# ScalarE's order of work in the stick-breaking loop, and one ring of four PSUM banks for scores and sums

**Profile.** How to read it: one execution, slowest core, us unless ns; L and a number is a source line. 1 busy time by engine, 2 the same in 40 slices (tenths; PEclk the granted TensorE clock), 3 DMA queues, 4 the chain that set the end, 5 groups by cost and what they waited for, 6 DMA issues and landing times.

```text
span 3546.7 us, 60119 instructions; the slowest of 8 cores (3528.3 to 3546.7 us)
## 1 busy us (share of the span) xinstructions
PE 2541.8 (72%) x15344; PEld 1220.3 (34%) x15344; DVE 1437.6 (41%) x3146; ACT 2033.9 (57%) x4420; POOL 866.6 (24%) x1477
## 2 busy tenths in 40 slices
PE   4876666657665888888848766666576659888887
PEld 2432222234332333333324332232343323333333
DVE  4432222230314566666544322222303145666665
ACT  3468888857563434434234688888575634434342
POOL 2012222222331322222220122222223313222221
PEclk9999999989897999999979999999898879999999
DMA  5100000000019856666451000000000198566663
GB/s 118 42 14 1 1 2 1 1 1 2 1 40 157 101 94 91 95 89 84 60 126 43 14 1 1 1 1 1 1 2 1 39 160 106 95 93 92 89 85 65
DMA packets 211381, 178.68 MB, mean 50 GB/s; under 512 B 6000, under 2 KB 187248, under 8 KB 211056
## 3 DMA queue, kind: packets, MB, share of 16 engines
q0 software_dynamic: 195072, 119.29, 26.5%
q1 hardware_dynamic: 15984, 55.53, 4.7%
HBM read 277.30 MB, written 16.78 MB: 83 GB/s over the span
## 4 chain that ended last, share of the span: by engine, by line
PE 37%; ACT 22%; issue 16%; DVE 12%; DMA 8%; POOL 3%; ACTq 1%; another core or an unknown queue 1%; DVEq 1%; POOLq 0%; SPq 0%
PE pb L628 9%; ACT arena L735 8%; DMA arena<-w_up 5%; PE pb L617 5%; ACT arena L723 4%; ACT arena L770 4%; PE pb L498 3%; DVE arena L1008 3%; DVE arena L1009 3%; PE pb L563 3%; PE pb L474 3%; PE pb L604 2%; ACT arena L805 2%; DVE arena L832 2%; PE pb L504 2%
## 5 line engine op out<-in xcount | busy, mean ns | idle before, releaser
L617 PE MATMUL pb<-arena 128*128 128x512 bf16 x2816 | 651.9, 388 | 137.2 <-DMA arena<-w_up 128.9
L832 DVE TENSOR_TENSOR arena<-arena 128x512 bf16<-128x512 bf16 (+6 forms) x972 | 303.7, 331 | 866.0 <-PE pb L505 437.0
L498 PE MATMUL pb<-arena,cbf_sb 128*128 128x512 bf16 (+3 forms) x640 | 224.3, 350 | 356.1 <-ACT arena L735 250.0
L617 PEld LDWEIGHTS pb<-arena 128*128 128x128 bf16 x2816 | 270.8, 99 | 516.1 <-issue 229.4
L728 ACT ACTIVATE arena<-arena 128x512 bf16<-128x512 f32 (+3 forms) x640 | 363.0, 567 | 132.8 <-ACT arena L723 114.6
L770 ACT ACTIVATE arena<-pb 128x512 bf16<-128x512 f32 (+3 forms) x640 | 317.8, 533 | 115.8 <-PE pb L577 64.3
L628 PE MATMUL pb<-arena 128*128 128x512 bf16 x1408 | 325.6, 395 | 54.8 <-POOL arena L1112 54.8
L805 ACT ACTIVATE arena<-pb,cw_sb 128x512 f32<-128x512 f32 x352 | 266.1, 774 | 163.2 <-PE pb L617 155.8
L723 ACT ACTIVATE arena<-pb 128x512 f32<-128x512 f32 (+3 forms) x640 | 337.1, 527 | 1.8 <-PE pb L491 1.5
L735 ACT ACTIVATE arena<-pb 128x512 bf16<-128x512 f32 (+3 forms) x640 | 330.2, 516 | 3.5 <-PE pb L505 3.3
L1106 POOL DMA_DIRECT2D arena<-w_up x176 | 164.6, 939 | 588.3 <-PE pb L617 582.9
(11 more groups left out here) (121 smaller groups left out, 3407.8 us busy)
## 6 DMA issues: line engine op xcount, KB each, us to landing
arena<-w_up POOLq DMA_DIRECT2D x176, 512.0 KB, 6.7
arena<-x SPq DMA_DIRECT2D x64, 512.0 KB, 4.9
out<-arena SPq DMA_DIRECT2D x32, 512.0 KB, 2.9
arena<-w_down POOLq DMA_DIRECT2D x22, 512.0 KB, 42.1
arena<-w_in POOLq DMA_DIRECT2D x16, 552.0 KB, 23.0
arena<-w_out POOLq DMA_DIRECT2D x16, 256.0 KB, 19.0
arena<-w_uq POOLq DMA_DIRECT2D x6, 192.0 KB, 4.1
arena<-g_mix SPq DMA_DIRECT2D x2, 512.0 KB, 5.4
```

Source lines behind the costliest of these rows:

```text
L498: pe.matmul(p[:, 0:n], lhsT=ntri, rhs=spt[:, 0:n], start=True, stop=False)
L617: ins = pe.matmul(p[:], lhsT=wup[gg % 3][:, kc, part * 128:(part + 1) * 128], rhs=h2T[:, kc, :], start=(kc == 0), stop=(kc == 7))
L832: return dve.tensor_tensor(out=out, in0=a, in1=b_, op=op)
```

**Timings so far.**

| what | value |
|---|---|
| median of 3 runs | 3545.55 us (3544.38 to 3587.26) |
| profiled execution: time, span of its slowest core | 3548.28 us, 3546.7 us |
| TensorE busy | 2541.8 us (72%) |
| ScalarE busy | 2033.9 us (57%) |
| VectorE busy | 1437.6 us (41%) |
| GpSimd busy | 866.6 us (24%) |
| chain that ended last, by engine | TensorE 37%, ScalarE 22%, issue 16%, VectorE 12%, DMA 8% |
| its largest lines in the stick-breaking loop | L735 (exp of the sum) 8%, L723 (exp z) 4% |

**Reference program.**

```python
z = jnp.einsum('bqhd,bkhd->bhqk', qb, kb, preferred_element_type=jnp.float32) * scale
visible = s_idx < t_idx
log_beta = jax.nn.log_sigmoid(z)
log_keep = jnp.where(visible, jax.nn.log_sigmoid(-z), 0.0)
tail = lax.cumsum(log_keep, axis=3, reverse=True) - log_keep
a = jnp.where(visible, jnp.exp(log_beta + tail), 0.0)
outs.append(jnp.einsum('bhqk,bkhd->bqhd', a.astype(v.dtype), vb))
```

**Modification.** ScalarE's tick was exp z of piece p, ln of piece p, exp of the sum of piece p-2. It becomes exp z of piece p, ln of piece p-1, exp of the sum of piece p-2. The mask on GpSimd moves with the ln. A piece's scores stay in their PSUM bank, one of a ring of four, until its sum is accumulated onto them there; the third matmul, which made z a second time, is left out. ScalarE has one more wait, on its own ln of piece p-3, before exp z.

```diff
@@ -225,9 +225,9 @@
                 qkv += 1
         for s0, s1, s2, s3, s4 in sb_ticks():
             if s0 is not None:
-                bk.use((b, "z", s0), s0 % 2)
+                bk.use((b, "z", s0), s0 % 4)
             if s2 is not None:
-                bk.use((b, "c", s2), 2 + s2 % 2)
+                bk.use((b, "c", s2), s2 % 4)
             if s4 is not None and s4 % NP == 0:
                 for i in range(n_ob):
                     bk.use((b, "o", s4 // NP, i), (4 if (s4 // NP) % 2 == 0 else 6) + i)
@@ -488,21 +488,22 @@
                     if s0 is not None:
                         h, (kb, c, lo, hi) = s0 // NP, PCS[s0 % NP]
                         p = fill((b, "z", s0))
-                        pe.matmul(p[:, 0:hi - lo], lhsT=KTz[:, h, kb * 128:(kb + 1) * 128], rhs=QT[:, h // 2, lo:hi], start=True, stop=True).then_inc(full[s0 % 2])
+                        pe.matmul(p[:, 0:hi - lo], lhsT=KTz[:, h, kb * 128:(kb + 1) * 128], rhs=QT[:, h // 2, lo:hi], start=True, stop=True).then_inc(full[s0 % 4])
                     if s2 is not None:
                         h, (kb, c, lo, hi) = s2 // NP, PCS[s2 % NP]
                         n = hi - lo
                         p = fill((b, "c", s2))
                         spt = sp_sb[s2 % 3]
                         wait_sp(pe, b, s2)
-                        pe.matmul(p[:, 0:n], lhsT=ntri, rhs=spt[:, 0:n], start=True, stop=False)
-                        if n > 128 or not DIAG[s2 % NP]:
+                        two = n > 128 or not DIAG[s2 % NP]
+                        ins = pe.matmul(p[:, 0:n], lhsT=ntri, rhs=spt[:, 0:n], start=False, stop=not two, skip_group_check=True)
+                        if two:
                             pe.wait_ge(d_lkz, b * 8 + h + 1)
                             need = lks_need[s2 % NP]
                             if need:
                                 pe.wait_ge(d_lks, (b * 8 + h) * NLKS + need)
-                            pe.matmul(p[:, 0:n], lhsT=nones, rhs=LKSb[h % 2][:, lo:hi], start=False, stop=False)
-                        pe.matmul(p[:, 0:n], lhsT=KTz[:, h, kb * 128:(kb + 1) * 128], rhs=QT[:, h // 2, lo:hi], start=False, stop=True).then_inc(full[2 + s2 % 2])
+                            ins = pe.matmul(p[:, 0:n], lhsT=nones, rhs=LKSb[h % 2][:, lo:hi], start=False, stop=True, skip_group_check=True)
+                        ins.then_inc(full[s2 % 4])
                     if s4 is not None:
                         h, idx = divmod(s4, NP)
                         kb, c, lo, hi = PCS[idx]
@@ -716,23 +717,27 @@
 
                 for s0, s1, s2, s3, s4 in sb_ticks():
                     if s1 is not None:
-                        idx = s1 % NP
-                        kb, c, lo, hi = PCS[idx]
+                        kb, c, lo, hi = PCS[s1 % NP]
                         n = hi - lo
                         p = is_full(act, (b, "z", s1))
-                        act.activation(out=e_sb[s1 % 3][:, 0:n], in_=p[:, 0:n], func=AF.Exp).then_inc(free[s1 % 2])
-                        is_taken(act, (b, "z", s1))
                         if s1 >= 3:
-                            is_full(act, (b, "c", s1 - 3))
-                            act.wait_ge(d_lks, (b * 8 + (s1 - 3) // NP) * NLKS + lks_no[(s1 - 3) % NP])
-                        act.activation(out=sp_sb[s1 % 3][:, 0:n], in_=e_sb[s1 % 3][:, 0:n], func=AF.Ln, bias=1.0).then_inc(d_sp)
+                            act.wait_ge(d_sp, b * NSB + s1 - 2)
+                        act.activation(out=e_sb[s1 % 3][:, 0:n], in_=p[:, 0:n], func=AF.Exp).then_inc(free[at[(b, "z", s1)][0]])
+                    if s2 is not None:
+                        kb, c, lo, hi = PCS[s2 % NP]
+                        n = hi - lo
+                        is_taken(act, (b, "z", s2))
+                        if s2 >= 3:
+                            is_full(act, (b, "c", s2 - 3))
+                            act.wait_ge(d_lks, (b * 8 + (s2 - 3) // NP) * NLKS + lks_no[(s2 - 3) % NP])
+                        act.activation(out=sp_sb[s2 % 3][:, 0:n], in_=e_sb[s2 % 3][:, 0:n], func=AF.Ln, bias=1.0).then_inc(d_sp)
                     if s3 is not None:
                         kb, c, lo, hi = PCS[s3 % NP]
                         n = hi - lo
                         k = acol(b, 0, s3)
                         p = is_full(act, (b, "c", s3))
                         wait_av(act, k - 3)
-                        act.activation(out=a_sb[k % 3][:, 0:n], in_=p[:, 0:n], func=AF.Exp).then_inc(free[2 + s3 % 2])
+                        act.activation(out=a_sb[k % 3][:, 0:n], in_=p[:, 0:n], func=AF.Exp).then_inc(free[s3 % 4])
                     if s4 is not None and s4 % NP == NP - 1:
                         h = s4 // NP
                         key = (b, "o", h, 0)
@@ -1060,9 +1065,9 @@
                             is_full(pool, (b, "c", (h - 1) * NP - 1))
                             pool.wait_ge(d_lks, (b * 8 + h - 1) * NLKS)
                         pool.memset(LKSb[h % 2], 0.0).then_inc(d_lkz)
-                    if s1 is not None and DIAG[s1 % NP]:
-                        pool.wait_ge(d_sp, b * NSB + s1 + 1)
-                        pool.tensor_tensor(out=sp_sb[s1 % 3][:, 0:128], in0=sp_sb[s1 % 3][:, 0:128], in1=mstrict, op=ALU.mult).then_inc(d_spm)
+                    if s2 is not None and DIAG[s2 % NP]:
+                        pool.wait_ge(d_sp, b * NSB + s2 + 1)
+                        pool.tensor_tensor(out=sp_sb[s2 % 3][:, 0:128], in0=sp_sb[s2 % 3][:, 0:128], in1=mstrict, op=ALU.mult).then_inc(d_spm)
                     if s3 is not None and DIAG[s3 % NP]:
                         k = acol(b, 0, s3)
                         is_taken(pool, (b, "c", s3))
```

**Estimate beforehand.** The prediction took ScalarE to bound the stick-breaking loop: 192 us gained, about 55 us given back, net near 135 us with the rest unchanged. It forecast 3410 us, between 3355 and 3480.

**Outcome.** Faster: a run takes 4.0% less time than it did.

| | before | change |
|---|---|---|
| median | 3544.97 us (3542.68 to 3587.26) | 3404.23 us (3397.8 to 3462.92) |
| ratio to before | 1 | 0.9599, 95% interval 0.9577 to 0.9621 |
| span of the profiled execution's slowest core | 3546.7 us (core 3) | 3403.3 us (core 5) |

The account below looks back on a forecast made before the run.

Parts of the forecast that it names:

- The main cause: ScalarE's stick-breaking loop: the ln waits for the exp z just ahead, costing about 0.30 us of a 1.81 us tick.
- The gross gain: ScalarE's loop: 0.30 us saved per piece over 640 pieces, 192 us, all on the path that sets the end.
- What is given back: Shorter way from ln to second exp: stalls at most of 256 diagonal pieces and at 16 head starts, about 55 us.
- a clock at half: Rival: TensorE, with less work, gets half its clock in the loop; kernel near 3620 us; chance of slower 0.04.
- The matmul left out: TensorE's loop: off the path that sets the end; leaving it out shortens TensorE's tick and keeps the slack.

**Why the prediction was right, and the two terms it missed.**

**The main cause.** The kernel went from 3544.97 to 3404.23 us, ratio 0.9599 (0.9577 to 0.9621), because ScalarE, which bounds the stick-breaking loop, no longer waits for its own exp before the ln that reads it. With the new order alone, on the old banks and with all three matmuls, the kernel took 3432.09 us (ratio 0.9664); with the ring and the two matmuls alone it took 3555.36 us (ratio 1.0005, 0.9986 to 1.0025). The 132.8 us that ScalarE stood idle before the ln in both loops are 0.0 after the change.

In what follows a head is the time from one head's output copy to the next, a mean over eight cores; a core computes 16 heads of 40 pieces each. The clock is TensorE's granted clock in the heads, as a share of 2.4 GHz.

**The gross gain: right.** The forecast read 0.30 us per piece, wait and lost overlap together, and made 0.30 x 640 = 192 us of it. A run of the change without the mask on sp, in which ScalarE's idle time before its two exps is 11 us instead of 39, had heads of 52.92 us at full clock, where the kernel before had 64.98: 12.06 us per head of 40 pieces, 0.30 us per piece, 193 us in 16 heads. Reading the starts was what made the size right: the idle time by itself, 132.8 us, would have given too little, since a waiting instruction also loses the 0.1 us by which independent ones overlap.

**What is given back: right in sum, by luck, and half right in kind.** The forecast was about 55 us, all by the shorter way from ln to second exp: 0.1 to 0.2 us at most diagonal pieces, and 1 to 2 us at each head start. Measured: a head is 8.87 us shorter instead of 12.06, so 51 us are given back. The way did shorten (from the start of a piece's ln to that of its second exp 1.89 us instead of 3.83, the median of 640 pieces on the slowest core), but at full clock the mask on it costs 54.86 - 52.92 = 1.9 us per head, 31 us and not 55. Nor is it spread as forecast: of 38.7 us that ScalarE stands idle before the two exps, 35.2 lie before the first 11 of a head's 40 pieces, and the 29 others, with half of the diagonal ones, have 3.5 (at a head's start the narrow diagonal pieces are three, not four). With the ln put last in the tick, so that half a microsecond more lies between ln and second exp, the kernel took 3369.93 us, 34 us less than the change; some 22 us of that remain between heads at full clock, the rest goes with the clock. The sum came out because a term that the forecast had at nothing filled the gap.

**That term is TensorE's clock.** The forecast named a clock at half as the way to a slower kernel, near 3620 us, and reckoned with none of it otherwise. The clock fell for part of the time, from 0.992 to 0.941 in the heads: in a head looked at closely it went to its lower level after the narrow first pieces, for much of some 17 us, matmuls of 0.38 us took 0.61, and ScalarE stood idle 0.70 and 0.84 us. With a matmul of zeros added in nearly every tick, where TensorE is idle, the clock was 0.996, a head took 55.06 instead of 56.11 us, 17 us in 16, and the kernel 3390.26 us: more work, and 14 us faster. 193 - 31 - 17 = 145 us, against 142 measured; the 3 us between stay open.

On matmuls the Trainium skill, page "Perfetto Trace Analysis", section "Matmul Optimizations", says that the matmul engine scales its power with utilization and that matmuls should run back to back. This case agrees, by the run with zeros just told. When it matters, the other runs show: with the ring and two matmuls under the old order the clock was lower still, 0.864, and the time did not change (ratio 1.0005).

**The matmul left out: wrong.** The forecast put it off the path that sets the end. That holds for the old order (ratio 1.0005). With the new order it stands on the shortened way from ln to second exp: with zeros put in its place in the change, the kernel took 3432.76 us, 28 us more. TensorE was not full then; with the new order and three matmuls it still stood idle 110 of 380 us before the sums, nearly all of it for the mask and the ln. But behind a late mask three matmuls and the multiplication by V take until after ScalarE needs them, and ScalarE's second exp stood idle up to 0.7 us for that multiplication. The step failed without harm to the sum, since the forecast charged TensorE nothing, and that holds only with the matmul left out.

**What to carry to other kernels.**

On an engine that bounds a loop, read the starts of neighbouring instructions, not the idle time alone: a dependent pair costs the wait and the overlap. An independent instruction between the two takes both away (two were tried, another piece's ln and another piece's exp); put it so that the rest of the chain keeps the most lag (exp, other exp, ln beat exp, other ln, other exp by 34 us, the clock's part included). Then follow the chain through every other engine again with the shorter tick: a matmul that was free under the old tick was worth 28 us here, though TensorE still had idle time, and an engine whose work has come onto the chain pays for its clock too.

**What the runs showed of the hardware that was not expected.**

- With one matmul fewer per tick TensorE's clock fell, and the same kernel with 512 columns of zeros more in nearly every tick was faster: heads of 55.06 us at a clock of 0.996 against 56.11 us at 0.941. The number of matmuls alone does not decide it: with as few of them the clock was 0.981 with the ln last in the tick and 0.991 without the mask on sp, where TensorE's longest waits before the sum are 0.9 and 1.0 us and not 1.4 (260 to 640 us of the slowest core).
- A clock of 0.864 in the loop, with one matmul fewer per tick, cost nothing where ScalarE's own wait set the tick (heads of 64.87 us, 64.98 before).
- Matmuls accumulate onto scores that ScalarE has read in between; no wait of its own shows for this in the traces, and with a third matmul, of zeros, behind them the kernel took the same 3432 us as with the old one that made the scores again.
